# A conv and forgetting-attention trunk on one core: pieces dealt out anew, stack copies a step later, five output buffers in the values' phase

**Profiler page.** The page is one execution under the profiler, slowest core; times in us unless marked ns, Lnnn a source line. Parts: engine busy times, 40 slices in busy tenths (PEclk is TensorE's granted clock), DMA queues, the critical chain, the costliest instruction groups (busy, mean ns, idle before and its releaser), DMA issues.

```text
span 1247.0 us, 15319 instructions
## 1 busy us (share of the span) xinstructions
PE 1139.8 (91%) x5434; PEld 936.3 (75%) x5434; DVE 766.9 (62%) x1160; ACT 599.7 (48%) x1022; POOL 573.4 (46%) x404
## 2 busy tenths in 40 slices
PE   7999999999999989998788888888888888878998
PEld 5787888888888767777677776777766777767887
DVE  6997766787652282104676666766757667676651
ACT  5533233323443352215657656576565765676430
POOL 4245664654555543223445444544454544545420
PEclk9999999999999999998989989899898998989999
DMA  5101111011442112534101011010110101101332
GB/s 203 68 1 68 68 68 68 8 60 69 132 157 95 67 59 60 168 97 141 35 18 52 18 52 35 19 51 19 52 35 18 40 30 52 35 2 51 119 123 97
DMA packets 47565, 81.30 MB, mean 65 GB/s; under 512 B 4609, under 2 KB 29313, under 8 KB 47490
## 3 DMA queue, kind: packets, MB, share of 16 engines
q1 hardware_dynamic: 30706, 71.93, 17.5%
q10 hardware_dynamic: 16784, 8.39, 2.2%
HBM read 63.27 MB, written 17.04 MB: 64 GB/s over the span
## 4 chain that ended last, share of the span: by engine, by line
PE 60%; DVE 13%; ACT 10%; issue 8%; DMA 2%; POOL 1%; ACTq 0%; SPq 0%; DVEq 0%
PE ps L677 18%; PE ps L653 16%; PE ps L760 7%; PE ps L905 6%; PE ps L851 4%; PE ps L812 4%; DVE neg_max L1806 3%; PE ps L832 3%; ACT pt_hi L1296 2%; DVE pt_lo L1820 2%; DMA v_dram<-v_out 1%; ACT p_small L1286 1%; ACT p_big L1286 1%; DVE ps L1800 1%; ACT w_hi L1042 1%
## 5 line engine op out<-in xcount | busy, mean ns | idle before, releaser
L653 PE MATMUL ps<-h_hi,w_hi 128*128 128x512 f32 x504 | 214.7, 426 | 0.3 <-DVE qn L1878 0.2
L2012 POOL TENSOR_TENSOR a_lo<-raw,a_hi 128x512 fp32r<-128x512 f32 x94 | 138.0, 1480 | 144.9 <-ACT a_hi L1070 144.7
L653 PE MATMUL ps<-h_hi,w_lo 128*128 128x512 f32 x504 | 202.5, 402 | 0.0
L653 PE MATMUL ps<-h_lo,w_hi 128*128 128x512 f32 x504 | 202.3, 401 | 0.0
L677 PE MATMUL ps<-b_hi,a_hi 128*128 128x512 f32 x456 | 179.3, 393 | 3.4 <-DVE b_lo L1527 3.1
L677 PE MATMUL ps<-b_lo,a_hi 128*128 128x512 f32 x456 | 177.6, 389 | 0.0
L677 PE MATMUL ps<-b_hi,a_lo 128*128 128x512 f32 x456 | 177.6, 389 | 0.0
L851 PE MATMUL ps<-pt_hi,v_st 128*128 128x256 f32 x320 | 93.8, 312 | 48.3 <-DVE pt_lo L1820 48.0
L2094 POOL TENSOR_TENSOR p_small<-p_small,rdenom 128x640 f32<-128x640 f32 (+1 forms) x64 | 69.0, 1078 | 138.3 <-DVE rdenom L1814 137.8
L812 PE MATMUL ps<-k,q 128*128 128x512 f32 (+5 forms) x384 | 98.9, 369 | 33.5 <-ACT p_small L1286 26.2
L1820 DVE TENSOR_TENSOR pt_lo<-ps,pt_hi 128x512 fp32r<-128x512 f32 (+1 forms) x160 | 97.2, 632 | 52.3 <-ACT pt_hi L1296 51.7
(11 more groups left out here) (190 smaller groups left out, 2340.2 us busy)
## 6 DMA issues: line engine op xcount, KB each, us to landing
raw<-in_w_cin SPq DMA_DIRECT2D x28, 512.0 KB, 4.4
w_raw<-in_w_ain SPq DMA_DIRECT2D x24, 512.0 KB, 3.5
xy<-in_x SPq DMA_DIRECT2D x16, 512.0 KB, 4.8
v_dram<-v_out ACTq DMA_DIRECT2D x16, 512.0 KB, 3.6
v_st<-v_dram SPq DMA_DIRECT2D x16, 512.0 KB, 3.8
raw<-in_w_cout SPq DMA_DIRECT2D x8, 512.0 KB, 4.6
x_dram<-xy SPq DMA_DIRECT2D x8, 512.0 KB, 4.1
vw_raw<-in_w_ain SPq DMA_DIRECT2D x16, 256.0 KB, 3.5
```

What stands on the lines that cost most here:

```text
L653: last = mm(ps[:, bank, :], st[slot][:, k, :], mov(k)[:, halves(h)], start=(at == 0 and (when or k == 0) and st is w_hi and mov is mov_hi) ...
L2012: TT(a_lo[:, i % RING, :, :], entry_source(i), a_hi[:, i % RING, :, :].bitcast(F32), ALU.subtract).then_inc(s_alo, 1)
```

**Starting point.**

| | before |
|---|---|
| median of 3 runs | 1248.2 us (1246.85 to 1248.71) |
| the profiled execution's own time | 1248.84 us |
| its span in the trace | 1247.0 us |
| TensorE matmul busy | 1139.8 us, 91% |
| VectorE busy | 766.9 us, 62% |
| ScalarE busy | 599.7 us, 48% |
| GpSimd busy | 573.4 us, 46% |

**Reference program.**

```python
def _attn_layer(x, norm_g, w_in, b_f, q_g, k_g, w_out):
    h = _rmsnorm(x, norm_g)
    proj = jnp.einsum('bsd,de->bse', h, w_in)          # columns q | k | v | gate z | forget
    ...
    q = _rmsnorm(to_heads(q), q_g)
    k = _rmsnorm(to_heads(k), k_g)
    v = to_heads(v)
    log_f = jnp.transpose(jax.nn.log_sigmoid(f_logit), (0, 2, 1))
    # s = q k^T / 8 + c_q - c_k, causal; o = softmax(s) v
    o = _forgetting_attention(q, k, v, log_f)
    o = o * jax.nn.silu(z)
    return x + jnp.einsum('bse,ed->bsd', o, w_out)
```

**Change tried.**

`PLAN` gets eight rows instead of four repeated ones, and eight places instead of seven: the new place lies behind the step's second scores. `stack_q_hi(it, 0)` goes from the end of step 4 to step 6, ahead of the third split and the second exponential; `stack_k_hi(it, 0)` from the end of step 6 to the same place in step 7; `stack_k_hi(it - 1, 1)` from the middle of step 2 to its end, and GpSimd's low part of it from step 2 to step 3. In the values' phase two more output buffers are laid over `pt_hi` and `pt_lo`, and the first loads of v stand behind all slice loads. Two pairs of semaphores become one each (not shown).

```diff
@@ -62,7 +62,8 @@
 CHUNKS = 20
 
 
-PLAN = ((2, 1, 1, 1, 1, 1, 1), (2, 1, 0, 0, 1, 1, 0), (2, 1, 1, 1, 1, 0, 0), (2, 1, 0, 1, 1, 0, 0))
+PLAN = ((3, 1, 1, 1, 2, 1, 0, 0), (2, 0, 1, 1, 0, 1, 1, 0), (2, 0, 1, 0, 1, 1, 0, 0), (2, 0, 1, 0, 1, 0, 0, 0),
+        (3, 0, 1, 1, 2, 1, 0, 0), (2, 0, 1, 1, 0, 1, 1, 0), (2, 0, 1, 0, 1, 1, 0, 0), (2, 0, 1, 1, 1, 0, 0, 0))
 UNITS = 6
 UNIT_READ = {1: 0, 3: 1, 4: 2, 5: 3}
 UNIT_NORMED = {2: 0, 4: 1, 5: 2, 6: 3}
@@ -71,18 +72,19 @@
 V_GROUPS = 2
 V_SLICES = V_GROUPS * KT
 V_RING = 3
+V_OUTS = 5
 V_BANKS = (2, 3, 0, 1, 4, 5, 6, 7)
 V_BANKS_K = (2, 3, 4, 5, 6, 7, 0, 1)
 
 
 def first_piece(i):
 
-    return sum(sum(PLAN[j % 4]) for j in range(i))
+    return sum(sum(PLAN[j]) for j in range(i))
 
 
 def v_stores(n, i):
 
-    return (n - i + V_RING - 1) // V_RING
+    return (n - i + V_OUTS - 1) // V_OUTS
 
 
 def keys(t, par):
@@ -332,7 +333,7 @@
         s_vd = sem("v_units_done")
         s_vhi = sem("v_hi_made")
         s_vlo = sem("v_lo_made")
-        s_vst = [sem(f"v_stored{i}") for i in range(V_RING)]
+        s_vst = [sem(f"v_stored{i}") for i in range(V_OUTS)]
         s_vl = [sem(f"v_landed{i}") for i in range(2)]
         s_qsq = sem("qk_squared")
         s_sqp = sem("head_squares_made")
@@ -370,14 +371,20 @@
         s_or = sem("out_residual_added")
         s_out = sem("out_stored")
         s_dve = sem("vector_steps")
-        s_zero = sem("sums_cleared")
+        s_zero = sem("forget_gap_then_sums_cleared")
         s_fc = sem("forget_lo_part_copied")
-        s_wz = sem("forget_gap_cleared")
 
         block = ctx.enter_context(nc.Block())
 
         def halves(h):
             return slice(h * HALF, (h + 1) * HALF)
+
+        def v_made(n):
+
+            i = n % V_OUTS
+            if i < V_RING:
+                return v_out[:, i, :, :]
+            return (pt_hi, pt_lo)[i - V_RING][:, :, :].rearrange("p a (k c) -> p (a k) c", c=P)
 
         def block_at(b, k):
 
@@ -520,7 +527,7 @@
 
                 if counted(CHUNKS * pair - 10 + 10 * side):
                     sp.wait_ge(s_pv, CHUNKS * pair - 10 + 10 * side)
-                for i in range(V_RING):
+                for i in range(V_OUTS):
                     sp.wait_ge(s_vst[i], 16 * v_stores(KT * (1 if pair < PAIRS // 2 else 2), i))
                 sp.dma_start(v_st[:, side, :, :].bitcast(F32), v_dram[2 * pair + side]).then_inc(s_vl[side], 16)
 
@@ -582,9 +589,8 @@
                         c_rows(0, it)
                         for j in range(3, V_SLICES):
                             load_slice(j)
-                            if j == 12:
-                                load_v(0, 0)
-                                load_v(0, 1)
+                        load_v(0, 0)
+                        load_v(0, 1)
                 else:
                     load_v(pair, 1)
 
@@ -940,12 +946,12 @@
             def pieces(it, i, proj, at):
 
                 if proj:
-                    plan = PLAN[i % 4]
+                    plan = PLAN[i]
                     first = first_piece(i) + sum(plan[:at])
                     for f in range(first, first + plan[at]):
                         piece(it, f)
                 else:
-                    for p in ((0, 1), (2,), (3,), (4,), (5,), (6,), ())[at]:
+                    for p in ((0, 1), (2,), (3,), (), (4,), (5,), (6,), ())[at]:
                         out_ahead(PER_AHEAD * i + p)
 
             def iteration(it, proj, att, before):
@@ -974,12 +980,13 @@
                         pe.wait_ge(s_z, 2 * it)
                     if att:
                         scores(it, i, 1)
+                    pieces(it, i, proj, 3)
                     for c in range(4):
                         if c < chunks:
                             pv(own, at, c)
                         if c + 2 < chunks:
                             transpose_p(own, at, c + 2)
-                        pieces(it, i, proj, 3 + c)
+                        pieces(it, i, proj, 4 + c)
 
             pe.wait_ge(s_ident, 3)
             iteration(0, True, False, False)
@@ -1290,6 +1297,9 @@
                 pair = it - 1
                 g, w = CHUNK0[at] + c, chunk_columns(STEPS[at][1], c)
                 act.wait_ge(s_ptr, CHUNKS * pair + g + 1)
+                if pair == 0 and g == 0:
+                    for i in range(V_RING, V_OUTS):
+                        act.wait_ge(s_vst[i], 16 * v_stores(2 * KT, i))
 
                 if counted(CHUNKS * pair + g - 1):
                     act.wait_ge(s_pv, CHUNKS * pair + g - 1)
@@ -1337,10 +1347,12 @@
 
                 t = V_BANKS[n % KT]
                 act.wait_ge(s_vd, n + 1)
-                act.wait_ge(s_icol, 16)
-                if counted(n - V_RING + 1):
-                    act.wait_ge(s_vst[n % V_RING], 16 * (n // V_RING))
-                A(v_out[:, n % V_RING, :, 0:DH], ps[:, t, :].rearrange("p (h d) -> p h d", d=DH), ACT.Copy,
+                act.wait_ge(s_irow, 32)
+                if counted(n - V_OUTS + 1):
+                    act.wait_ge(s_vst[n % V_OUTS], 16 * (n // V_OUTS))
+                if n == V_RING:
+                    act.wait_ge(s_cst, 64)
+                A(v_made(n)[:, :, 0:DH], ps[:, t, :].rearrange("p (h d) -> p h d", d=DH), ACT.Copy,
                   scale=inv_col[:, t:t + 1]).then_inc(s_vhi, 1)
 
             def v_store(n):
@@ -1348,7 +1360,7 @@
                 g, t = n // KT, V_BANKS[n % KT]
                 act.wait_ge(s_vlo, n + 1)
                 act.dma_start(v_dram[KT * g:KT * (g + 1), :, t, :].rearrange("h p c -> p h c"),
-                              v_out[:, n % V_RING, :, :].bitcast(F32)).then_inc(s_vst[n % V_RING], 16)
+                              v_made(n).bitcast(F32)).then_inc(s_vst[n % V_OUTS], 16)
 
             def values():
 
@@ -1383,19 +1395,16 @@
                     if last and i == 7:
                         y2_split(0, None)
                         y2_split(1, None)
-                    if att and i == 2:
-                        stack_k_hi(it - 1, 1)
                     if proj and i in UNIT_NORMED:
                         guess(it, UNIT_NORMED[i])
                     if not att and i == 0:
                         forget_low()
                     if not att and i in (2, 5, 6):
                         forget((2, 5, 6).index(i))
-                    if not att and i == 5:
-                        v_slice_high(0)
-                        v_slice_high(1)
-                    if not att and i == 7:
-                        v_slice_high(2)
+                    if proj and i == 6:
+                        stack_q_hi(it, 0)
+                    if proj and i == 7:
+                        stack_k_hi(it, 0)
                     if chunks > 2:
                         pt_split(own, at, 2)
                     if att:
@@ -1404,15 +1413,18 @@
                         pt_split(own, at, 3)
                     if proj and i in UNIT_READ:
                         square(it, UNIT_READ[i])
+                    if not att and i == 5:
+                        v_slice_high(0)
+                        v_slice_high(1)
+                    if not att and i == 7:
+                        v_slice_high(2)
                     if att and i == 1:
                         z_silu(it - 1)
                     if last and i == 7:
                         for k in range(2, 6):
                             y2_split(k, None)
-                    if proj and i == 4:
-                        stack_q_hi(it, 0)
-                    if proj and i == 6:
-                        stack_k_hi(it, 0)
+                    if att and i == 2:
+                        stack_k_hi(it - 1, 1)
                     if chunks and STEPS[at][1] % 2 == 0:
                         out_copy(own, at)
                     if not proj and i == 0:
@@ -1844,8 +1856,8 @@
             def v_low(n):
                 t = V_BANKS[n % KT]
                 dve.wait_ge(s_vhi, n + 1)
-                STT(v_out[:, n % V_RING, :, DH:P], ps[:, t, :].rearrange("p (h d) -> p h d", d=DH),
-                    inv_col[:, t:t + 1], v_out[:, n % V_RING, :, 0:DH].bitcast(F32), ALU.mult, ALU.subtract)\
+                STT(v_made(n)[:, :, DH:P], ps[:, t, :].rearrange("p (h d) -> p h d", d=DH),
+                    inv_col[:, t:t + 1], v_made(n)[:, :, 0:DH].bitcast(F32), ALU.mult, ALU.subtract)\
                     .then_inc(s_vlo, 1)
 
             NEWTON = 3
@@ -2137,8 +2149,8 @@
                     if not proj and i == 0:
                         for k in BY_GPSIMD:
                             y2_low(k)
-                    if att and i == 2:
-                        pool.wait_ge(s_pn, 16 * it - 11)
+                    if att and i == 3:
+                        pool.wait_ge(s_pn, 16 * it - 9)
                         stack_k_lo(it - 1, 1)
                     if proj and i == 7:
                         if att:
```

More of the change, by code:

```diff
@@ L325, in hybrid @@
         s_z = sem("z_evacuated")
-        s_icol = sem("inv_column_landed")
-        s_irow = sem("inv_stored")
```

(11 more changed lines are left out.)

**Predicted.** TensorE was taken to lose its time behind in-order ScalarE, with the softmax chain binding next. From 1248 us, 45 (6.5 per pair over seven pairs) and 4 (values' phase, first pair) came off: 1199 us, range 1174 to 1234.

**Outcome.** The kernel now needs 1.3% less time.

The changed kernel takes 1230.97 us (1226.75 to 1234.32) against 1247.53 us (1245.63 to 1248.71): a ratio of 0.9867, with an interval of 0.9832 to 0.9902. It is 16.6 us faster; 1199 us were forecast.

What follows compares the result with a forecast made beforehand.

Steps and rivals of the forecast that it cites:

- The waits of 3.62 us for the split and 3.74 us for the exponential go with the copies: Attention pairs, TensorE behind ScalarE's k and q copies: nearly all goes, entered as 3.0 and 3.7 us per pair.
- The 1.33 and 1.42 us behind the second head's k copies mostly go: Attention pairs: with these copies behind the third split, both TensorE waits mostly go, entered as 2.5 us per pair.
- The q copies cost some 2 us of new waiting ahead of the third split: Step 6, where ScalarE had room only after that split: some 2 us of new waiting, entered as minus 2.5 per pair.
- 6.5 us a pair, since the softmax chain binds next: Attention pairs: 6.5 us taken of an ideal 10.7, because VectorE's chain (neg_max, Newton steps) shortens less than TensorE's waits.
- the way to the other side: GpSimd's late k low part and q copies holding the third split stall over 3 us each: 1255 us; slower, chance 0.07.
- The clock gives back 4 us a pair: Slow matmuls after TensorE's long waits: an estimated 2 us in each of two long episodes, entered as 4 per pair.
- Seven pairs, and nothing in the last iteration: Attention phase: the gain of 6.5 us per pair counted over seven pairs, 45 us, with no term for the last iteration.
- The new deal has no price: The new deal of the pieces over the steps: it evens the steps and has no price of its own.
- Five buffers give 3 us, the first iteration 1: Values' evacuations end earlier, so about 3 of the 4.50 us first-exponential wait go; the attention-free first pair gains about 1.

**Why the prediction was right in direction and wrong in size.**

**The main cause.** The copies of the high parts of q and k stood in ScalarE's order ahead of exponentials and splits, and moving them a step later makes the whole gain: with them and GpSimd's low part of k put back, and the new deal and the five buffers kept, the kernel took 1248.69 us, a ratio of 1.0003 to the kernel before. The gain is 16.6 us and not 49 because the scores of a head need the low parts of q and k too, which VectorE and GpSimd make from the high ones. After the move these come last. TensorE waits 3.59 us for the low part of q and 2.33 us for that of k in each pair. With only GpSimd's low part of the second head's k made first in its step, ahead of a weight split, the kernel took 1205.09 us, which is 25.9 of the 32.0 us by which the forecast of 1199 us was missed. With the old deal of the pieces as well it took 1205.53 us, and with VectorE's low part of q made early on top of that 1187.92 us.

For an average over five pairs, from the first scores of iteration 2 to those of iteration 7, the time falls into three parts: the idle time ahead of TensorE's instructions, what the lower clock cost (one less the granted clock, times the pair's time; an estimate within 0.4 us, as the clock has two decimals), and the rest. "Old deal" means that the pieces are dealt as before.

| kernel | us a pair | idle | granted clock | lost to clock | rest |
|---|---|---|---|---|---|
| before | 78.4 | 10.6 | 0.94 | 4.7 | 63.1 |
| changed | 75.7 | 9.8 | 0.96 | 3.0 | 62.9 |
| changed, old deal | 74.4 | 8.9 | 0.98 | 1.5 | 64.0 |
| changed, copies put back | 79.0 | 11.5 | 0.93 | 5.5 | 62.0 |
| changed, low q early | 75.3 | 8.5 | 0.95 | 3.8 | 63.0 |
| changed, low k first | 73.0 | 7.6 | 0.97 | 2.2 | 63.2 |
| changed, low k first, old deal | 73.3 | 7.3 | 0.97 | 2.2 | 63.8 |
| changed, low k first, low q early, old deal | 70.0 | 6.0 | 1.00 | 0.0 | 64.0 |

The rest hardly moves, 62.0 to 64.0 us. The changed kernel waits nearly as long as the one before, 9.8 us for 10.6; by this estimate more than half of what it gained in a pair, 1.7 of 2.7 us, is clock.

**Point by point.**

- *The waits of 3.62 us for the split and 3.74 us for the exponential go with the copies.* Right. No wait for the exponential stands in these pairs any more, and the longest one for the splits is 1.3 us.
- *The 1.33 and 1.42 us behind the second head's k copies mostly go.* Only in part. The first is gone, but a split earlier in the same step is waited for 0.97 us, where it was 0.29; the second is 1.27 us. 0.8 us is gained of the 2.5 forecast.
- *The q copies cost some 2 us of new waiting ahead of the third split.* About 1.2 us: 1.16 us in that place.
- *6.5 us a pair, since the softmax chain binds next.* This is the step that failed. 2.7 us a pair were measured. It was not the softmax that bound next but the low parts of the stacks, 5.9 of the 9.8 us of waiting that are left. The prediction named k's low part, but only as the way to the other side, all or nothing, with nothing in the sum; q's it did not name. That k's low part moved from step 2 to step 3 is in the diff, and that a weight split is GpSimd's first work of step 3 is in the kernel. The low part of q stays last in VectorE's step 7; while TensorE had its long wait ahead of that place, this cost nothing (q's low part ended at 884.64 us, the scores began at 885.06).
- *The clock gives back 4 us a pair.* About 1.7 us by the table. The new waits are long enough to lower it again: in the 3 us after five of the 3.6 us waits it was 0.74, 0.75, 1.00, 0.50 and 0.53.
- *Seven pairs, and nothing in the last iteration.* The last iteration was left out of the sum, and lost 9.3 us. 6.6 us of these came back in the run with the low part of k first. The other 2.7 us lie ahead of the scores of the second head, where this run takes 43.1 us and the kernel before 40.5. 2.0 of them fall between the iteration's first scores and the next ones (8.54 us for 6.50), where VectorE's multiply took 2.77 us beside GpSimd's work on k, and 0.94 before; no run took that collision away by itself.
- *The new deal has no price.* Wrong: with the old deal alone put back the kernel took 1221.63 us, 9.3 less. With the low part of k first it makes no difference (1205.53 and 1205.09 us). So it has no fixed price. Against the old deal it makes each wait for a low part 0.7 us longer (3.59 for 2.87 and 2.33 for 1.61 us) and the waits for the splits 0.6 us a pair shorter; in the changed kernel the clock fell further with it (0.96 for 0.98), with the low part of k first it did not (0.97 in both). Whether it would matter with both low parts early wasn't tried.
- *Five buffers give 3 us, the first iteration 1.* Right in size: the lead is 1.7 us at the start of the values and 3.3 at their end, and the wait for the first exponential falls from 4.50 to 2.07 us, so that the scores behind it start 5.1 us earlier (570.02 for 575.10). Which part is the buffers' own wasn't taken apart.

**What to carry to other kernels.**

When work is moved later on one engine, follow its product to every engine that makes something of it and to the last reader, and price the slack of each: here the high halves had it and the low halves hadn't. Look also at what a buffer's release feeds in the tail, where the loop's slack is gone. And where waits lower TensorE's clock, the gain of shortening one isn't its length: 1.3 us off a wait gave 0.4 us a pair while the clock still fell behind it, and 3.3 us a pair once it didn't.

**What the runs showed of the hardware.**

**The clock.** Six waits of 3.6 us in the run with only the low part of k first were followed by a granted clock of 0.50 to 0.60 in the next 3 us. With the old deal as well, six waits of 2.86 us gave 0.50 to 0.56. Eleven of 2.3 to 2.5 us gave 0.50 to 0.65 in the kernel with only the low part of q early. In the changed kernel it isn't so regular: of eleven waits of 2.3 and 3.6 us in a row, four were followed by 1.00 and the others by 0.50 to 0.75. With only the old deal put back, six of 2.84 to 2.89 us gave 1.00 twice and 0.54 to 0.74 otherwise. So the length of a wait alone doesn't decide it. In the fastest kernel (low k first, low q early, old deal) six waits of 1.60 us gave 1.00; a seventh, of 1.65 us, gave 0.72, and it stood 4 us behind one of 2.31 us. From the first scores of one pair to those of the next, with the same work in between, the changed kernel takes 75.0 to 77.3 us. Matmuls of 512 columns start 0.23 us apart at the one level (2.4 GHz) and 0.43 us at the other (1.2 GHz). The Trainium skill, "TensorE: Matmul & The Clock Gate", section "What's actually happening", has the clock at just these two levels; the rows at 0.23 and 0.43 us agree.

**VectorE and GpSimd hold each other up.** VectorE's multiply of two SBUF tensors took 0.67 us alone and 2.14 us when it began inside GpSimd's 2.35 us on k (787.26 to 789.40, with GpSimd done at 788.85), while a reduction that reads PSUM took its usual 0.42 us inside the same stretch. The other way round, GpSimd took 2.90 us when VectorE was on q first (785.70 to 786.92, with GpSimd's work on k begun at 786.22). The Trainium skill, "SBUF — State Buffer", section "SBUF: two separate sides", says that a VectorE instruction with two SBUF inputs and a GpSimd instruction that reads SBUF want the same pair of ports, which the earlier one holds to its end while the other is blocked; the rows here agree. So bringing two low parts together in time has a price: with q early, k's took 0.55 us more.
